# Loading three weight matrices by row tiles instead of column halves, beside a stream of expert rows

## The chip, the cores and the metric

One core of a Trainium2 chip (trn2) runs the whole program. The metric is the device time of one execution in microseconds (us). All arithmetic is in float32.

## The reference

The input is 256 tokens of width 1024. A first block has two layers, a second block one. What matters here is the first block, whose feed-forward part (PEER) gives every token 128 experts (8 heads, 16 each), each a row of two tables:

```python
for i in range(DEPTH):                      # 2 layers
    mix = mlstm_mixer(x, ...) if i == 0 else mla_mixer(x, w_dq, ..., w_out, ...)
    x = layer_norm(DN_ALPHA * x + mix, ...)
    x = layer_norm(DN_ALPHA * x + peer_ffn(x, w_q, sub_keys, u, v), ...)
    x = x + sigmoid(x @ ple_w_gate[i]) * (p[i] @ ple_w_proj[i])

def peer_ffn(x, w_q, sub_keys, u, v):
    q = (xt @ w_q).reshape(T, 8, 2, 128)
    s = einsum('thcd,hcnd->thcn', q, sub_keys)
    s1, i1 = top_k(s[:, :, 0], 16)
    s2, i2 = top_k(s[:, :, 1], 16)
    top_s, top_pos = top_k(s1[..., :, None] + s2[..., None, :], 16)
    gates = softmax(top_s)
    act = gelu(einsum('thkd,td->thk', u[expert_idx], x))
    return einsum('thk,thkd->td', gates * act, v[expert_idx])
```

The second block (a sparse attention, a stick-breaking attention, a gated feed-forward) follows and is not touched.

## The kernel before

**Windows.** The 256 tokens are two blocks (tb 0 and 1) of 128, one token on each partition. A layer and a token block make a window, four in all (r = 0 to 3). In a window 128 expert rows a token are gathered. A row is 8 KB (its `u` and its `v`, 1024 numbers each), so one gather for 128 tokens (line 1040, on GpSimd's queue) brings 1 MB (2^20 bytes). There are eight buffers for such gathers in `arena`. The rows are treated in 64 groups of two. VectorE makes the dot product with x (L1710, `head`), ScalarE the gelu, VectorE multiplies by the gate (L1721, `coef`), ScalarE scales the `v` halves (L1092, `arena<-arena,coef`), and TensorE adds them up by transposes into two banks of PSUM (L513, `tail`). Only then is the buffer free (`row_free`), and GpSimd issues the gather that comes four groups later.

**Slots.** Between the groups each engine runs the rest of the model, cut into slots. `weave` (line 84) fixes by hand how many slots stand before which group: after group k, `ceil((k+1) * n / over)` of the n slots are done. The engines wait for one another by semaphores alone, and each works its own list in order. In window 0 these are the 41 slots of `first_slots`, which compute queries, scores and the choice of experts of the second token block, and end the choice of the first. In windows 1 and 2 they are the slots of `next_slots`: the sum of the window before and its normalisation (`sum_slots`), the gate (`ple_slots`), the attention projections (`mla_slots`), the attention (`attend`), its output matrix (`out_slots`), and the queries, scores and choice for layer 1 (`pq_slots`). There are 78 of them over 62 groups; the queries stand in slots `pq 0` to `pq 7`, the scores in four of `pq 3` to `pq 9`, and the choice of experts, on VectorE, in 20 slots from `CHOOSE_FROM = 5` on (`choose`: four units of two heads, five slots each). Window 3 has 17 slots, in the first 24 groups.

**Weights.** `ring` has NW = 4 buffers of 2 MB (16 KB on each partition). `take` assigns them in turn as the TensorE part of the program asks for matrices. The one SyncE queue issues the loads in that same order (line 992), each when the load four before it in the ring is used up (`rec["done"]`). A matrix of 1024 rows is loaded by halves of 512 columns (`rows`, line 331): all eight row tiles of 128 rows, in runs of 512 numbers, 2 KB. So one load is enough for one finished sum: `tok` and `pq_half` open a bank of PSUM, add over the eight row tiles and close it.

## Time and profile before

| what | value |
|---|---|
| median of 3 runs | 2321.8 us (2319.48 to 2323.9) |
| the profiled execution: its own time | 2322.97 us |
| the profiled execution: its span in the trace | 2321.0 us |
| busy: PE, DVE, ACT, POOL | 74%, 53%, 38%, 27% of the span |
| mean DMA rate over the span | 321 GB/s |
| packets and bytes of the gathers' queue (q0) | 74720, 539.80 MB |
| packets and bytes of SyncE's queue (q1) | 92288, 202.55 MB |
| the four windows, as the text cuts them | 205 to 579, to 981, to 1385, to 1713 us |

PE is TensorE, DVE VectorE, ACT ScalarE, POOL GpSimd, SP SyncE. The rate of the DMA engines is given as GB/s with MB of 10^6 bytes; "DMA share" is how busy the 16 engines are with packets, which says less than the rate, because a packet that takes long counts as busy too. An engine's idle time has a releaser, the event that ended it. The chain of waits is followed back from the last instruction.

### The profile page before, as it was taken

The numbers are of one execution on the slowest core, as the hardware profiler recorded it, in microseconds if no ns is written. First come the engines' busy times: TensorE is split into PE (matmuls) and PEld (weight loads), VectorE is DVE, ScalarE is ACT, GpSimd is POOL, SyncE is SP. The second block draws the span as 40 slices with busy tenths as digits, with TensorE's granted clock in tenths as the row PEclk, the third lists the DMA queues.
The fourth block names the chain that finished last, engine by engine and source line by source line (L and its number), as shares of the span: only waits on it lengthen the run. The fifth ranks groups of instructions, "written<-read, shape, count | busy, mean of one in ns | idle before, by whom it ended". The sixth has DMA issues, their size and how long they took to land.

```text
span 2321.0 us, 23416 instructions
## 1 busy us (share of the span) xinstructions
PE 1725.9 (74%) x8852; PEld 1383.2 (60%) x8852; DVE 1227.5 (53%) x3136; ACT 892.8 (38%) x1293; POOL 621.4 (27%) x587
## 2 busy tenths in 40 slices
PE   8996854555777785576878557555668799989998
PEld 5456744454556575555668455445557677758863
DVE  3646786876545569754556975455532346520001
ACT  1111554555545544544553455444441035410000
POOL 1001443344433333343242344345440000000000
PEclk9998976777888886788888778777789699999999
DMA  7637999999999999999999999999974552344340
GB/s 273 229 127 308 384 400 413 413 397 422 391 417 413 416 415 408 400 390 416 413 417 415 407 370 409 416 421 421 421 289 163 202 197 109 109 145 145 109 181 36
DMA packets 167696, 744.49 MB, mean 321 GB/s; under 512 B 11312, under 2 KB 18032, under 8 KB 100256
## 3 DMA queue, kind: packets, MB, share of 16 engines
q0 software_dynamic: 74720, 539.80, 56.7%
q1 hardware_dynamic: 92288, 202.55, 23.8%
q8 instruction: 70, 1.15, 0.2%
q10 hardware_dynamic: 576, 0.66, 0.1%
q14 instruction: 42, 0.34, 0.0%
HBM read 741.91 MB, written 1.05 MB: 320 GB/s over the span
## 4 chain that ended last, share of the span: by engine, by line
PE 45%; DMA 29%; DVE 13%; ACT 5%; POOL 4%; issue 3%; another core or an unknown queue 1%; SPq 0%; DVEq 0%; POOLq 0%
PE bank L295 36%; DMA arena<-in_uv,eidx 26%; PE bank L513 9%; DVE arena L1710 4%; POOL arena L1040 3%; ACT arena L1092 3%; DMA ring<-in_peer_w_q 2%; DVE y_tok L1643 1%; DVE y_tok L1639 1%; DVE y_tok L1676 1%; DVE y_tok L1677 1%; DVE y_tok L1673 1%; ACT L1092 1%; DMA ring<-in_cmp_w_k 1%
## 5 line engine op out<-in xcount | busy, mean ns | idle before, releaser
L513 PE MATMUL bank<-ident,arena 128*128 128x128 f32 x4096 | 696.9, 339 | 471.3 <-ACT arena L1092 471.1
L513 PEld LDWEIGHTS bank<-ident,arena 128*128 128x128 f32 x4096 | 615.9, 178 | 556.1 <-ACT arena L1092 543.2
L1040 POOL DMA_INDIRECT arena<-in_uv,eidx x512 | 587.0, 1147 | 1085.6 <-PE bank L513 828.4
L1710 DVE CUSTOM_DVE_ANT_0 arena<-arena,x_tok 128x1024 f32<-128x1024 f32 x512 | 622.2, 1224 | 440.7 <-DMA arena<-in_uv,eidx 437.2
L1092 ACT ACTIVATE arena<-arena,coef 128x1024 f32<-128x1024 f32 x512 | 560.0, 1141 | 265.1 <-DVE coef L1721 260.1
L295 PE MATMUL bank<-xT,ring 128*128 128x256 f32 (+2 forms) x2528 | 459.0, 344 | 48.0 <-DMA ring<-in_peer_w_q 31.6
L295 PEld LDWEIGHTS bank<-xT,ring 128*128 128x128 f32 (+1 forms) x2528 | 405.8, 196 | 94.7 <-issue 31.7
L1092 ACT ACTIVATE glu<-dots 128x2 f32<-128x2 f32 x256 | 52.0, 203 | 432.7 <-DVE dots L1710 419.3
L295 PE MATMUL bank<-ring,xT 128*128 128x512 f32 (+4 forms) x480 | 188.0, 547 | 1.0 <-DVE xT L2091 1.0
L1092 ACT ACTIVATE arena<-bank 128x256 f32<-128x256 f32 (+5 forms) x84 | 35.9, 432 | 317.0 <-PE bank L295 315.8
L295 PEld LDWEIGHTS bank<-ring,xT 128*128 128x128 f32 x480 | 89.5, 199 | 87.0 <-issue 81.4
L1092 ACT ACT_TABLE_LOAD x95 | 121.9, 1283 | 2.7 <-PEq L2174 0.8
L295 PE MATMUL bank<-ring,arena 128*128 128x512 f32 x240 | 103.5, 593 | 1.6 <-ACT arena L1092 1.0
L2113 DVE TENSOR_TENSOR arena<-arena,bank 128x256 f32<-128x256 f32 x22 | 9.3, 421 | 150.8 <-PE bank L295 150.8
L1092 ACT ACTIVATE work_region<-bank 128x512 f32<-128x512 f32 (+3 forms) x80 | 38.6, 502 | 112.2 <-PE bank L295 80.7
L295 PEld LDWEIGHTS bank<-ring,arena 128*128 128x128 f32 x240 | 45.4, 190 | 58.7 <-issue 57.6
L1721 DVE TENSOR_TENSOR coef<-glu,gate 128x2 f32<-128x2 f32 x256 | 41.0, 160 | 69.7 <-ACT glu L1092 66.6
L1083 POOL TENSOR_SCALAR work_region<-work_region 128x384 f32<-128x384 f32 x8 | 9.3, 1169 | 242.8 <-DVEq L2025 242.7
L1092 ACT ACTIVATE sdv<-var 128x1 f32<-128x1 f32 (+2 forms) x17 | 3.5, 204 | 179.4 <-DVE var L1908 139.6
L1492 DVE SCALAR_TENSOR_TENSOR ring<-ring,silu_cT 128x512 f32<-128x512 f32 x84 | 63.2, 752 | 3.0
L295 PE MATMUL bank<-ring,work_region 128*128 128x128 f32 (+1 forms) x208 | 55.2, 412 | 1.1 <-issue 0.7
L2100 DVE TENSOR_TENSOR y_tok<-bank,arena 128x512 f32<-128x512 f32 x8 | 5.5, 690 | 93.8 <-PE bank L295 93.8
(234 smaller groups left out, 1212.5 us busy)
## 6 DMA issues: line engine op xcount, KB each, us to landing
ring<-in_peer_w_q SPq DMA_DIRECT2D x16, 2048.0 KB, 23.2
ring<-in_w_ada SPq DMA_DIRECT2D x12, 2048.0 KB
ring<-in_w_in_2r SPq DMA_DIRECT2D x10, 2048.0 KB, 10.6
ring<-in_ple_w_gate SPq DMA_DIRECT2D x8, 2048.0 KB, 40.4
ring<-in_a_w_in SPq DMA_DIRECT2D x6, 2048.0 KB, 10.7
ring<-in_w_ffn_gate SPq DMA_DIRECT2D x5, 2048.0 KB
ring<-in_w_ffn_up SPq DMA_DIRECT2D x5, 2048.0 KB, 9.8
ring<-in_w_ffn_down SPq DMA_DIRECT2D x5, 2048.0 KB, 9.2
```

The lines of the kernel that those rows point to most:

```text
L295: return nc.tensor.matmul(o, l, r, start=start, stop=stop)
L513: ins = nc.tensor.matmul(bank(f"pe{l}_{tb}_{c // 4}")[:, (c % 4) * P:(c % 4 + 1) * P], gath[:, s, D + c * P:D + (c + 1) * P], ident[:, :], ...
L1040: pool.indirect_dma_start(gath[:, i % SLOTS, :], None, a["uv"], bass.IndirectOffsetOnAxis(ap=eidx[:, tb, i:i + 1], axis=0)).then_inc(sem(f ...
L1092: return nc.scalar.activation(o, i, fn, **kw)
L1492: ins = v.scalar_tensor_tensor(w[:, k, :], w[:, k, :], scT[:, k:k + 1], w[:, k - 1, :], ALU.mult, ALU.add)
L1639: step.go(v.max(vals[:, i, lo:lo + 8], s[:, i, :]))
L1643: step.go(v.max_index(idx[:, i, lo:lo + 8], vals[:, i, lo:lo + 8], s[:, i, :]))
L1673: step(v.tensor_tensor(eq, p12f[:, e, :, :].unsqueeze(3).broadcast_to([P, UH, 16, 16]), iota16[:, :].unsqueeze(1).unsqueeze(1).broadcast_t ...
L1676: step(v.tensor_tensor(eq, eq, i4[:, :, e, :].unsqueeze(2).broadcast_to([P, UH, 16, 16]), ALU.mult))
L1677: step(v.tensor_reduce(i12[:, e, :, :], eq, AX, ALU.add))
L1710: v.tensor_tensor_reduce(out=gath[:, s, 0:D], in0=gath[:, s, 0:D], in1=xt[:, tb, :], scale=1.0, scalar=0.0, op0=ALU.mult, op1=ALU.add, acc ...
L1721: v.tensor_tensor(coef[:, s:s + GRP], glu[:, s:s + GRP], gate[:, tb, k * GRP:(k + 1) * GRP], ALU.mult).then_inc(sem("coef"), 1)
```

## The change

Three matrices are loaded in another shape, in the windows and in the piece of `ple_slots` behind them: the query matrix `peer_w_q` in all but the first use (12 loads), `ple_w_gate` (8 loads) and `b_w_out` (4 loads). The number of loads and their 2 MB stay. `deep(w, k0, n)` takes n whole row tiles: 4 tiles of 1024 columns (runs of 4 KB) of the gate and output matrices, 2 tiles of 2048 columns (runs of 8 KB) of the query matrix. One load is then a part of every sum: `half_tok` runs slots 0a, 1a, 0b, 1b (both column halves over the first four row tiles, then over the last four), with two banks open from 0a on, and `pq_deep` keeps four banks open over the four loads and closes them all in slot 7. Part loads are released by semaphores of their own. Since all four query sums end in slot 7, the evacuations on ScalarE move to slot `pq 8`, the scores to `pq 9` to `pq 12`, and `CHOOSE_FROM` from 5 to 11, which makes `PQ_SLOTS` 33 instead of 27 and `next_slots` 84 slots over the same 62 groups. In `first_slots` queries stay in slots 2 to 9, scores go from 5, 7, 11, 16 to 12, 13, 14, 16; the choice stays where it was.

```diff
-CHOOSE_FROM = 5
+CHOOSE_FROM = 11
...
+        def deep(w, k0, n):
+            return w[k0 * P:(k0 + n) * P, :].rearrange("(k p) n -> p k n", p=P)
+
+        def half_tok(name, src, w, ts, part, half):
+            o = open_(name) if part == 0 else bank(name)
+            for k in range(4):
+                ins = mm(o[:, :], src[:, 4 * part + k, ts], w[:, k, half * 512:half * 512 + 512],
+                         part == 0 and k == 0, part == 1 and k == 3)
+            if part == 1:
+                close(ins, name)
+            elif half == 1:
+                ins.then_inc(sem("first_half"), 1)
+                nhalf[0] += 1
...
+        def pq_deep(l, tb, i):
+            part, side = i // 2, i % 2
+            if side == 0:
+                key_w["d"] = take(deep(a["peer_w_q"][l], part * 2, 2), 2, 2048)
+            w, rec = key_w["d"]
+            for j in (2 * side, 2 * side + 1):
+                nm = f"pq{l}_{tb}_{j}"
+                if part == 0:
+                    open_(nm)
+                    held.add(place[nm][0])
+                for e in range(4):
+                    for k in range(2):
+                        ins = mm(bank(nm)[:, e * P:(e + 1) * P], w[:, k, (4 * j + e) * P:(4 * j + e + 1) * P],
+                                 xT[:, 2 * part + k, cols(tb)], part == 0 and k == 0 and e == 0,
+                                 part == 3 and k == 1 and e == 3)
+                if part == 3:
+                    close(ins, nm)
+                    held.discard(place[nm][0])
+            if side == 1:
+                if part == 3:
+                    last_use(rec, nm)
+                else:
+                    ins.then_inc(sem("pq_part"), 1)
+                    npart[0] += 1
+                    rec["done"] = (sem("pq_part"), npart[0])
...
-            for half in range(2):
-                w, rec = take(rows(a["ple_w_gate"][l], half * 512, 512), KC, 512)
-                tok(f"pg{l}_{tb}_{half}", xT, w, cols(tb), 512, KC, ks=range(0, 4))
-                yield f"gate {half}a"
-                tok(f"pg{l}_{tb}_{half}", xT, w, cols(tb), 512, KC, ks=range(4, 8))
-                last_use(rec, f"pg{l}_{tb}_{half}")
-                yield f"gate {half}b"
+            for part in range(2):
+                w, rec = take(deep(a["ple_w_gate"][l], part * 4, 4), 4, D)
+                for half in range(2):
+                    half_tok(f"pg{l}_{tb}_{half}", xT, w, cols(tb), part, half)
+                    if half == 1:
+                        used(rec, f"pg{l}_{tb}_1", part)
+                    yield f"gate {half}{'ab'[part]}"
...
                 if i < 8:
-                    pq_half(l, tb, i // 2, i % 2)
-                if i % 2 == 1 and 0 <= (i - 3) // 2 < 4:
-                    scores(l, tb, (i - 3) // 2)
+                    pq_deep(l, tb, i)
+                if 9 <= i < 13:
+                    scores(l, tb, i - 9)
```

**The loads, on SyncE.** This is SyncE's list for the second half of window 1 and for what window 2 needs first. `in_b_w_out` is the output matrix, `in_peer_w_q` the queries', `in_keysT` the sub-keys of the scores, `in_pT_wp` and `in_ple_w_gate` belong to the gate, `in_kv_w_down_r` to the attention's projections. Before:

```order
L992 DMA ring<-in_b_w_out 128x8x512 x2
L992 DMA ring<-in_peer_w_q 128x8x512 x2
L992 DMA ring<-in_keysT 128x2048
L992 DMA ring<-in_peer_w_q 128x8x512 x2
L997 DMA lnp<-in_lnp 128x2048
L992 DMA ring<-in_pT_wp 128x2x1280
L992 DMA ring<-in_ple_w_gate 128x8x512 x2
L992 DMA ring<-in_kv_w_down_r 128x8x512
```

and now:

```order
L1039 DMA ring<-in_b_w_out 128x4x1024 x2
L1039 DMA ring<-in_peer_w_q 128x2x2048 x4
L1044 DMA lnp<-in_lnp 128x2048
L1039 DMA ring<-in_keysT 128x2048
L1039 DMA ring<-in_pT_wp 128x2x1280
L1039 DMA ring<-in_ple_w_gate 128x4x1024 x2
L1039 DMA ring<-in_kv_w_down_r 128x8x512
```

The sub-keys now stand behind all four query loads. With four ring buffers, the first gate load waits for the third query load to be used (slot `pq 5`) instead of for the sub-keys (slot `pq 9`), and the second for the fourth (`pq 7`).

**The queries, on TensorE.** This is the same stage of window 1 on TensorE. `bank<-xT,ring` are the queries, `bank<-ring,work_region` 128x128 the scores, `bank<-ident,arena` the groups of expert rows (16 transposes each). Before:

```order
L295 MATMUL bank<-xT,ring 128x128 x32
L295 MATMUL bank<-ring,work_region 128x128 x4
L513 MATMUL bank<-ident,arena 128x128 x16
L295 MATMUL bank<-xT,ring 128x128 x16
L513 MATMUL bank<-ident,arena 128x128 x16
L295 MATMUL bank<-xT,ring 128x128 x16
L295 MATMUL bank<-ring,work_region 128x128 x4
L513 MATMUL bank<-ident,arena 128x128 x16
```

and now:

```order
L295 MATMUL bank<-xT,ring 128x128 x16
L561 MATMUL bank<-ident,arena 128x128 x16
L295 MATMUL bank<-xT,ring 128x128 x32
L561 MATMUL bank<-ident,arena 128x128 x32
L295 MATMUL bank<-ring,work_region 128x128 x4
L561 MATMUL bank<-ident,arena 128x128 x16
L295 MATMUL bank<-ring,work_region 128x128 x8
```

The queries are no longer mixed with scores; all eight slots stand before two plain groups of rows, and the scores come behind.

## Rows read from the trace of the kernel before

**Rows 1.** Busy time and DMA rate of the four windows and what follows
```profile
core 0: us, PE busy (x) PEld busy (x) DVE busy (x) ACT busy (x) POOL busy (x), PEclk, DMA share, GB/s
205.00:579.00 374.00, 213.04 (x1315) 194.73 (x1316) 279.65 (x814) 184.26 (x232) 144.17 (x126) 0.76 1.00 405
579.00:981.00 402.00, 283.00 (x1694) 241.64 (x1693) 251.24 (x652) 198.11 (x274) 143.77 (x129) 0.81 1.01 408
981.00:1385.00 404.00, 290.30 (x1709) 244.43 (x1709) 253.84 (x653) 199.56 (x275) 143.53 (x129) 0.82 1.00 404
...
1713.00:2321.00 608.00, 555.29 (x2286) 415.42 (x2286) 170.95 (x393) 120.96 (x259) 12.19 (x14) 0.93 0.40 143
```
**Rows 2.** DMA queues, 1500 to 1700 us: gathers alone
```profile
DMA packets 11561, 84.24 MB, mean 421 GB/s; under 512 B 1284, under 2 KB 1284, under 8 KB 1284
```
**Rows 3.** GB/s in 40 slices, 1810 to 1910 us: loads in 2 KB runs alone
```profile
GB/s 378 289 24 0 0 0 10 278 320 388 263 0 15 295 404 388 389 388 385 253 6 0 278 406 155 0 0 7 0 0 53 400 399 387 387 387 387 387 387 185
```
**Rows 4.** GB/s in 40 slices, 2225 to 2321 us: loads in 4 KB runs alone
```profile
GB/s 418 196 36 348 418 408 418 119 0 0 193 420 261 0 0 20 316 101 0 0 0 0 7 0 0 0 0 0 0 0 0 0 0 0 0 0 142 77 0 218
```
**Rows 5.** DMA queues, 1100 to 1180 us: gathers and 2 KB loads together
```profile
DMA packets 7178, 33.03 MB, mean 413 GB/s; under 512 B 442, under 2 KB 442, under 8 KB 4051
...
q0 software_dynamic: 3509, 25.59, 77.3%
q1 hardware_dynamic: 3665, 7.39, 24.6%
```
**Rows 6.** Start of window 0, TensorE, in order of time
```profile
223.16 16.44 PE L295 MATMUL bank<-xT,ring 128*128 128x128 f32 x128 [21.07 <-DMA ring<-in_peer_w_q]
...
240.33 1.91 PE L513 MATMUL bank<-ident,arena 128*128 128x128 f32 x16
```
**Rows 7.** Start of window 0, GpSimd: the first gather that needs a freed buffer
```profile
242.51 1.46 POOL L1040 DMA_INDIRECT arena<-in_uv,eidx  x1 [39.08 <-PE bank L513]
```
**Rows 8.** Start of window 0: TensorE busy, clock, DMA share, GB/s
```profile
215.00:240.00 25.00, 16.84 (x134) 0.76 1.04 392
240.00:255.00 15.00, 15.00 (x138) 1.00 0.94 328
```
**Rows 9.** Query slots of window 1, TensorE, in order of time
```profile
853.37 3.74 PE L295 MATMUL bank<-xT,ring 128*128 128x128 f32 x32
856.94 1.06 PE L295 MATMUL bank<-ring,work_region 128*128 128x128 f32 x8
857.83 1.92 PE L513 MATMUL bank<-ident,arena 128*128 128x128 f32 x16
865.11 5.62 PE L295 MATMUL bank<-xT,ring 128*128 128x128 f32 x32 [5.36 <-DMA ring<-in_peer_w_q]
```
**Rows 10.** The choice of window 1, VectorE: two group starts, one unit apart
```profile
880.21 1.22 DVE L1710 CUSTOM_DVE_ANT_0 arena<-arena,x_tok 128x1024 f32<-128x1024 f32 x1
...
882.50 0.87 DVE L1639 MAX8 y_tok<-work_region 128x8 f32<-128x128 f32 x4
...
906.49 1.23 DVE L1710 CUSTOM_DVE_ANT_0 arena<-arena,x_tok 128x1024 f32<-128x1024 f32 x1
```
**Rows 11.** The 16 groups of the choice, windows 1 and 2, by engine
```profile
846.00:960.00 114.00, 69.08 (x429) 63.94 (x427) 101.81 (x346) 50.12 (x65) 34.93 (x34) 0.72 1.01 410
1248.00:1364.00 116.00, 68.01 (x432) 63.06 (x430) 101.69 (x347) 50.17 (x65) 37.45 (x34) 0.75 0.99 397
```
**Rows 12.** Slices about the end of the choice, windows 1 and 2
```profile
940.00:960.00 20.00, 9.96 (x47) 8.58 (x45) 18.86 (x61) 7.19 (x10) 5.99 (x7) 0.57 1.00 408
960.00:980.00 20.00, 13.30 (x84) 11.46 (x85) 11.93 (x26) 14.14 (x17) 10.43 (x10) 0.87 0.95 378
...
1340.00:1360.00 20.00, 9.97 (x54) 8.91 (x53) 19.41 (x78) 10.18 (x13) 6.01 (x6) 0.76 0.98 377
1360.00:1380.00 20.00, 12.49 (x73) 10.61 (x72) 14.23 (x31) 12.57 (x16) 10.25 (x9) 0.73 0.84 315
```
**Rows 13.** The normalisation in window 1: VectorE's wait, GpSimd's, the slice
```profile
595.25 0.16 DVE L1451 RECIPROCAL rstd<-sdv 128x1 f32<-128x1 f32 x1 [1.78 <-ACT sdv L1092]
...
604.88 1.85 POOL L1040 DMA_INDIRECT arena<-in_uv,eidx  x1 [7.95 <-PE bank L513]
...
600.00:620.00 20.00, 19.07 (x93) 14.19 (x94) 10.89 (x22) 11.33 (x15) 7.97 (x8) 0.85 0.89 342
```

More of the change, by code:

```diff
@@ L65 @@
 SUM_SLOTS = ("sum", "move", "turn", "stats", "sqrt", "apply")
-PLE_SLOTS = ("turn x", "move x", "gate 0a", "gate 0b", "gate 1a", "gate 1b", "product", "add")
+PLE_SLOTS = ("turn x", "move x", "gate 0a", "gate 1a", "gate 0b", "gate 1b", "product", "add")
 MLA_SLOTS = ("turn x", "move x", "ckv", "cq a", "cq b", "kr", "rms", "rms sqrt", "rms scale", "turn c", "move c", "kn",
@@ L70 @@
 ATT_SLOTS = NA + 7
-OUT_SLOTS = ("out 0a", "out 0b", "out 1a", "out 1b", "add", "sqrt", "apply")
+OUT_SLOTS = ("out 0a", "out 1a", "out 0b", "out 1b", "add", "sqrt", "apply")
 USTEPS = 5
-CHOOSE_FROM = 5
+CHOOSE_FROM = 11
 PQ_SLOTS = CHOOSE_FROM + USTEPS * UNITS + 2
@@ L297, in _ @@
         nw = [0]
+        nhalf = [0]
         def take(src, kc, n, p=P):
@@ L338, in feat, with used @@
             return ins
+        def deep(w, k0, n):
[10 more added lines that the diff above has]
+                nhalf[0] += 1
+        def used(rec, name, part):
+            if part == 0:
+                rec["done"] = (sem("first_half"), nhalf[0])
+            else:
+                last_use(rec, name)
         def featT(name, w, src, wc, kc, m=P):
@@ L483, in scores @@
                 last_use(rec, nm)
+        def pq_deep(l, tb, i):
[5 more added lines that the diff above has]
+                nm = f"pq{l}_{tb}_{j}"
+                if part == 0:
+                    open_(nm)
[11 more added lines that the diff above has]
+                    last_use(rec, nm)
+                else:
+                    ins.then_inc(sem("pq_part"), 1)
+                    npart[0] += 1
+                    rec["done"] = (sem("pq_part"), npart[0])
+        npart = [0]
         transposes("xT1", xt, KC, 0, x_ready[0], X_MIX)
@@ L689, in out_slots @@
                 moved(pe, f"lO_{tb}_{g}")
-            for half in range(2):
-                w, rec = take(rows(a["b_w_out"][0], half * 512, 512), KC, 512)
-                nm = f"mix1_{tb}_{half}"
-                tok(nm, M["oT"], w, slice(0, P), 512, KC, ks=range(0, 4))
-                yield f"out {half}a"
-                tok(nm, M["oT"], w, slice(0, P), 512, KC, ks=range(4, 8))
-                last_use(rec, nm)
-                yield f"out {half}b"
+            for part in range(2):
+                w, rec = take(deep(a["b_w_out"][0], part * 4, 4), 4, D)
+                for half in range(2):
+                    half_tok(f"mix1_{tb}_{half}", M["oT"], w, slice(0, P), part, half)
+                    if half == 1:
+                        used(rec, f"mix1_{tb}_1", part)
+                    yield f"out {half}{'ab'[part]}"
             yield "add"
@@ L722, in first_slots @@
                 if 2 <= i < 10:
-                    pq_half(0, 1, (i - 2) // 2, i % 2)
-                for j, at in enumerate((5, 7, 11, 16)):
+                    pq_deep(0, 1, i - 2)
+                for j, at in enumerate((12, 13, 14, 16)):
                     if i == at:
@@ L1201, in ple_slots @@
             yield "gate 0a"
+            yield "gate 1a"
             yield "gate 0b"
             gate(0)
-            yield "gate 1a"
             yield "gate 1b"
@@ L1262, in out_slots @@
             yield "out 0a"
+            yield "out 1a"
             yield "out 0b"
-            yield "out 1a"
             yield "out 1b"
@@ L1276, in pq_slots @@
             for i in range(PQ_SLOTS):
-                if i % 2 == 0 and 0 <= (i - 2) // 2 < 4:
-                    queries(l, tb, (i - 2) // 2)
-                if i % 2 == 0 and 0 <= (i - 4) // 2 < 4:
-                    scores(l, tb, (i - 4) // 2)
+                if i == 8:
+                    for j in range(4):
+                        queries(l, tb, j)
+                if 10 <= i < 14:
+                    scores(l, tb, i - 10)
                 m = (i - CHOOSE_FROM - USTEPS) // USTEPS
@@ L1290, in first_slots @@
                     evac_T("xT1", xT, 1)
-                if i in (4, 6, 8, 10):
-                    queries(0, 1, (i - 4) // 2)
-                for j, at in enumerate((6, 8, 12, 17)):
+                if i in (10, 11):
+                    for j in (2 * (i - 10), 2 * (i - 10) + 1):
+                        queries(0, 1, j)
+                for j, at in enumerate((13, 14, 15, 17)):
                     if i == at:
@@ L1747, in ple_slots @@
             yield "gate 0a"
+            yield "gate 1a"
             yield "gate 0b"
-            yield "gate 1a"
+            yield "gate 1b"
             product(0)
-            yield "gate 1b"
             yield "product"
@@ L1832, in out_slots @@
             yield "out 0a"
+            yield "out 1a"
             yield "out 0b"
             residual("mix1", tb, 0)
-            yield "out 1a"
             yield "out 1b"
```

## The prediction

> **What bounds the kernel now.** I read first the table of busy time by window [rows 1]. From 205 to 1713 us the DMA rate lies between 404 and 408 GB/s in windows 0 to 2, while no compute engine is busy for more than three quarters of the time. Behind 1713 us the rate is 143 and TensorE works 555 of 608 us; the change touches nothing there but a few slots at its start. Next I looked for what the DMA engines can do at most. Where gathers run alone the rate is 421 GB/s [rows 2]. One gather of 1.0486 MB therefore takes 2.49 us and a group of two 4.98 us. So the 64 groups of a window need 319 us, and the weights fill most of what is left of window 1's 402. The windows are bound by DMA, less the places where the rate falls. Those I looked for in slices and in the order of time, and three matter:
>
> - **The start of window 0.** TensorE waits 21.07 us for the first query load, then works off queries before its first group at 240.33 [rows 6]. GpSimd had its eight gathers issued and waited 39.08 us for a freed buffer [rows 7]. The rate is 392 and then 328 GB/s [rows 8].
> - **The normalisation in windows 1 and 2.** VectorE waits 1.78 us for a square root, GpSimd 7.95 us for a buffer, and the slice shows 342 GB/s [rows 13].
> - **The choice of experts in windows 1 and 2.** In 846 to 960 us, 16 groups with four units of choice, VectorE is busy 101.81 of 114 us, in window 2 101.69 of 116 [rows 11]. From 880 us on it does not wait at all: one unit and four groups take 26.3 us [rows 10], while DMA needs 19.9 us for four groups. Until then DMA stays busy only because gate and projection weights for the next window fill the gap. The slices at the end show what is lost: 408 and 378 in window 1, 377 and 315 in window 2 [rows 12].
>
> **The runs.** Of the loads that change, 12 are query loads (2 KB to 8 KB runs) and 12 gate and output loads (2 KB to 4 KB). Each is 2.097 MB, so 25.2 MB of each kind. Alone, 2 KB runs reach 387 GB/s [rows 3] and 4 KB runs 418, 408, 418, about 415 [rows 4]. For 8 KB runs from SyncE's queue there is no stretch alone; the nearest row is that of the gathers, whose rows are 8 KB too, 421. That the price holds beside gathers follows from a mixed stretch [rows 5]: 25.59 MB of gathers would take 60.8 of the 80 us, so 7.39 MB of 2 KB loads took 19.2 us, 385 GB/s. Query loads then go from 65.0 to 59.8 us in all, the others from 65.0 to 60.6: **-9.6 us**. The bounds are -10.5 (all at 421) and 0 (see the rule below).
>
> The rate of the 2 KB loads is what decides this term, and the row says that they cost 8% more time a byte than gathers [rows 3, 2]. The Trainium skill says the contrary: in "DMA: Bandwidth & Descriptors", Specifications, transfers of 512 bytes and more run at line rate. By that rule this term would be nothing; it is the third rival below. The trace disagrees so far, with 387 against 421 GB/s.
>
> **The share.** In the mixed stretch the two queues get packets one for one, 3509 against 3665 [rows 5], so a 2 KB load gets a fifth of the rate and an 8 KB load would get half. A query load, which waits in front of TensorE today, lands in some 10 us instead of 25. TensorE's wait of 5.36 us for one at 865 us [rows 9] (and a like one in window 2) goes. I cost this at nothing by itself: DMA is saturated in that wait, and what a load gains the gathers lose. If this cover is not there, up to 5 us a window are gained.
>
> At the start of window 0 it does count. All four query loads are now in front of the sub-keys, and with half the rate two of them have landed by about 225 us, when TensorE can run its lead slots. ScalarE no longer stands in its lead slots waiting to evacuate a query bank. TensorE's first group comes near 232 us, eight before 240.33 [rows 6], while the gathers and loads issued at once last until 245. The hole from 240 to 255, 15 us at 328 instead of 421 GB/s [rows 8], is 3.3 us: **-3.3 us** (bounds -5, with the part before 240, and 0).
>
> **The order of slots.** Six more slots stand over the same 62 groups, 1.35 a group instead of 1.26. TensorE's work does not change: a query slot is 3.74 us, a score 1.06, a group 1.9 [rows 9], and the eight query slots with 5.9 groups take 40 us, while DMA needs 29 for the groups and 13 for 5.5 MB of loads beside them. They are level; nothing is added. What is late next is the choice. It began three slots before the last query, on a VectorE that had time to spare while TensorE and DMA were full: the first unit's 34 us from 846 to 880 are 8 us longer than the bare 26. Now it begins in group 45, behind the queries, with nothing else to hide in, and the gate loads for the next window have moved ahead of it: the first is released in query slot 5, not by the last score, the second in slot 7.
>
> So I make up the account of the 15 groups of choice now. VectorE needs the 101.8 us of sixteen groups [rows 11], less one group of 2.4 (two products, 880.21 to 882.50 [rows 10], and the multiplication by the gate), with small gaps 101 us. DMA needs 74.7 us for 15 groups. Gathers can run ahead into free buffers, in the old stretch by two rows (34 gathers were issued in it for 16 groups); I take three, 7.5 us. The second gate load and the projections' load add 10.3 us. That leaves DMA idle for 8.5 us; with the first load partly in it less, with the second out of it more. I take 9. Before, from the slices against 421 GB/s, window 1 lost 0.6 + 2.0 = 2.7 us and window 2 2.1 + 5.0 = 7.1 [rows 12]. The difference is 6.3 + 1.9: **+8.2 us**. The bounds are -6 (both gate loads still in it and a fourth row ahead, idle 2 us each) and about +20 (both ahead of it, idle 15 each), or +34 if gathers cannot run ahead at all.
>
> **Small parts.** With the denser slots the square root of the normalisation (slot 4) falls in the group before its use (slot 5); in windows 1 and 2 VectorE's 1.78 us wait goes, while ScalarE's scaling of one group comes some 1.5 us later. The hole of 3.8 us (342 instead of 421 for 20 us [rows 13]) shrinks by about 1 each: **-2 us** (bounds -4 and +2). A gate load's gain in the idle part of the choice is no gain: **+0.7 us**. The gate's first half is closed a slot later, but its evacuation and product still have a slot before they are needed, and behind window 3 the last matmul comes at the same time: 0. Four banks held open leave two to rotate, in slots that open no other: 0. The semaphores added are on instructions that exist: 0.
>
> **Sum.** -9.6 - 3.3 + 8.2 - 2 + 0.7 = -6.0 us on the profiled execution's 2322.97 us (span 2321.0), that is 2317.0. The median of the runs, 2321.8, is 1.2 lower, and so I forecast **2315.8 us**. A measurement of this kernel can tell a difference of about 0.2%, 4.6 us, from none.
>
> **The rivals.**
>
> *The choice costs nothing more* (chance 0.20). If the gathers run far enough ahead and the gate loads still reach into the choice, its term is 0 instead of +8.2: 2307.6 us. For it: window 1 loses only 2.7 us there today. Against it: the bare VectorE time exceeds the gathers' by 26 us in each window.
>
> *The choice runs dry* (0.22; slower). VectorE is the bound for 101 us in both windows, the gate loads are both gone by group 45, and the gathers find only some 7.5 us of free buffers. DMA idles 15 to 20 us each time instead of 2.7 and 7.1, which costs 20 to 30 us against gains of 14.2 (9.6 + 3.3 + 2 - 0.7): 2328 to 2338, 2330 as the likeliest. The sign turns where the two idle times together pass 24 us; beyond 29 it can be measured. For it: the first gate load is released near group 41 and gets a third of the rate, so it may well be landed by 45. Against it: behind the choice full buffers let the engines catch some of it up, since their own work on a group is less than DMA's 4.98 us.
>
> *The longer runs save nothing* (0.16). If a packet is cut or paid for in another way than by its run, or the page's rule holds, the first term and the small +0.7 are gone: -3.3 + 8.2 - 2 = +2.9, 2324.7 us. Against it: gathers with 8 KB rows and loads with 4 KB runs both run faster than 387 GB/s [rows 2, 4].
>
> *The forecast* has 0.42, with a range of its own of 2310 to 2321.
>
> **How the numbers follow.** Faster by over 0.2% means below 2317.2: two thirds of the forecast's chance (0.27), nearly all of the first rival's (0.19), a little of the third's (0.01): 0.47. Slower means above 2326.4: most of the second (0.18) and some of the third (0.05) and of the others: 0.25. The rest, 0.28, lies within. For the range I leave out the lower half of the first rival and the upper part of the second: 2306 to 2331.
>
> **What would show it.** The mean rate in mixed stretches such as 1100 to 1180 us should rise from 413 to 418 or more, with about one packet of a load for one of the gathers, and a query load should land in 10 to 15 us. In window 0 the first transposes of rows should start by about 232 us and the rate should stay above 410 up to 255. TensorE's waits for query loads in windows 1 and 2 should be gone. From about group 45 of windows 1 and 2, VectorE should be busy over 95% for some 100 us, without waiting for gathers, and towards its end the DMA rate should fall to between 350 and 400, more than before. If the rate holds at 410 there, the first rival is right; if it falls to 350 for 50 us and more, the second. The forecast is wrong altogether if VectorE waits for gathers in the choice, or if a new wait on TensorE, for ScalarE's evacuation of four query banks at once, shows up between queries and scores.

## The result, and the profile after

The changed kernel takes **2345.36 us** (median of 5 runs, 2342.71 to 2349.62) against 2321.8: a ratio of 1.0107, with a 95% interval of 1.0094 to 1.0121. That is 24 us slower where 6 us faster was forecast, and above the whole range of the prediction. The profiled execution, 2349.62 us (span 2347.7), is the slowest of the five, so its rows show some 4 us more than the median.

First the table by window, from the same ends of the windows as [rows 1], here 205, 578, 995 and 1413 us (the last row is what follows window 3). Columns: busy us of PE, PEld, DVE, ACT, POOL, granted clock, DMA share, GB/s.

```profile
205.00:578.00 373.00, 218.37 (x1314) 200.54 (x1315) 277.02 (x800) 179.88 (x226) 145.02 (x126) 0.75 1.00 406
578.00:995.00 417.00, 282.39 (x1698) 240.17 (x1698) 250.86 (x653) 198.21 (x275) 144.22 (x130) 0.82 0.98 394
995.00:1413.00 418.00, 283.72 (x1705) 235.73 (x1704) 253.59 (x653) 199.61 (x274) 145.91 (x128) 0.83 0.96 389
...
1740.00:2347.00 607.00, 555.22 (x2286) 415.39 (x2286) 170.97 (x393) 120.52 (x258) 11.63 (x12) 0.93 0.40 143
```

The whole loss lies in windows 1 and 2: 417 and 418 us instead of 402 and 404. No engine has more to do (VectorE 250.86 us, before 251.24). What fell is the rate, from 408 and 404 to 394 and 389 GB/s. Where it fell the slices show, with the same columns:

```profile
740.00:760.00 20.00, 14.70 (x75) 13.64 (x76) 12.18 (x32) 17.70 (x30) 4.69 (x5) 0.70 0.94 379
760.00:780.00 20.00, 14.83 (x85) 11.55 (x84) 10.14 (x21) 11.31 (x19) 10.84 (x10) 0.91 0.93 368
864.00:980.00 116.00, 58.48 (x296) 52.95 (x296) 103.96 (x355) 53.30 (x67) 35.64 (x33) 0.66 0.91 353
1282.00:1400.00 118.00, 56.19 (x299) 49.48 (x298) 103.85 (x352) 53.60 (x67) 37.37 (x35) 0.71 0.88 343
880.00:900.00 20.00, 9.74 (x55) 8.73 (x54) 19.42 (x61) 8.35 (x12) 6.17 (x6) 0.76 1.02 416
900.00:920.00 20.00, 10.89 (x55) 9.33 (x54) 19.38 (x74) 9.62 (x12) 7.58 (x6) 0.60 0.91 359
920.00:940.00 20.00, 8.34 (x43) 7.52 (x44) 19.42 (x70) 9.97 (x12) 6.07 (x6) 0.66 0.86 315
940.00:960.00 20.00, 8.05 (x42) 7.33 (x41) 19.32 (x71) 9.02 (x11) 6.86 (x6) 0.74 0.82 312
960.00:980.00 20.00, 11.99 (x64) 10.76 (x62) 17.67 (x49) 10.21 (x13) 6.06 (x7) 0.57 0.83 310
1160.00:1180.00 20.00, 14.59 (x75) 11.91 (x74) 12.41 (x30) 16.79 (x30) 6.23 (x6) 0.79 0.86 333
```

- **The choice of experts.** VectorE is busy 19.4 of every 20 us, and behind 900 us the rate is 359, 315, 312 and 310 GB/s. Against 421, that is 18.4 us of idle DMA in window 1, and 21.6 in window 2 (298, 299, 322 and 310 from 1320 to 1400 us), where before it was 2.7 and 7.1 [rows 12]. Such a figure is an estimate: the time that the missing bytes would have taken at the 421 GB/s of [rows 2].
- **The attention slots**, 740 to 780 us in window 1 and 1160 to 1200 in window 2: 379 and 368, then 333 and 379 GB/s, which is 4.5 and 6.2 us. Before, the rate was 413 and 416 GB/s there. In 736 to 780 us GpSimd waited 24.9 us for freed buffers, but it waited 23.4 us there before as well: the gathers were held back just as long, and what is missing now is the loads that moved meanwhile.

What SyncE's queue moved says why. The queues in 864 to 980 us, first before, then after (packets, MB, share of the engines' time):

```profile
q0 software_dynamic: 5262, 38.30, 80.5%
q1 hardware_dynamic: 3519, 8.47, 19.2%
```

```profile
q0 software_dynamic: 5053, 36.74, 81.3%
q1 hardware_dynamic: 1556, 4.14, 9.2%
```

Half of the loads that moved during the choice are no longer there. They moved earlier: from the window's start to group 44 the queue brought 20.07 MB before and 25.22 MB after, in window 1. One reason is the order: SyncE's issues of the gate loads, first before, then after, come 36 us sooner, ahead of group 44 at 864 us.

```profile
881.72 1.01 SPq L992 DMA_DIRECT2D ring<-in_ple_w_gate  x2
```

```profile
845.79 9.26 SPq L1039 DMA_DIRECT2D ring<-in_ple_w_gate  x2
```

The other is the speed of a load. In 712 to 724 us a query load in 8 KB runs moves beside the gathers:

```profile
DMA packets 713, 5.06 MB, mean 422 GB/s; under 512 B 71, under 2 KB 71, under 8 KB 120
...
q0 software_dynamic: 353, 2.56, 51.5%
q1 hardware_dynamic: 360, 2.49, 50.0%
```

Packets go one for one, 353 against 360, as before (536 against 511 in the same stretch), but now a load's packet is as long as a gather's, so the load takes half of the rate instead of a fifth. The gathers get the other half, and the groups behind them come later: group 44's gate multiplication stands 286 us after the window's start, 277 before.

The start of window 0, to be held against [rows 6] and [rows 8]: TensorE in order of time, then two slices.

```profile
214.35 17.07 PE L295 MATMUL bank<-xT,ring 128*128 128x128 f32 x128 [13.34 <-DMA ring<-in_peer_w_q]
231.25 1.91 PE L561 MATMUL bank<-ident,arena 128*128 128x128 f32 x16
```

```profile
215.00:240.00 25.00, 25.00 (x207) 25.00 (x207) 22.47 (x75) 11.79 (x15) 3.76 (x3) 0.91 1.01 420
240.00:255.00 15.00, 9.63 (x75) 9.39 (x73) 3.86 (x7) 2.97 (x4) 5.64 (x6) 0.89 1.02 419
```

The window starts earlier by 9 us, at 420 instead of 392 and 328 GB/s, yet it ends at 578 as before (579): from 380 to 540 us the rate is 395 instead of 409. Other kernels below with the same start keep part of the gain and end the window at 570 to 575.

### The profile page after: what moved, and what is told of

It is laid out like the page before. It is cut to its first block, busy times and chain, and to the rows that moved or that the text cites. A ratio compares the mean times of both kernels' runs of the same rounds, so it can differ in the third digit from the quotient of the medians.

```text
span 2347.7 us, 23401 instructions
## 1 busy us (share of the span) xinstructions
PE 1723.7 (73%) x8852; PEld 1378.3 (59%) x8852; DVE 1226.9 (52%) x3136; ACT 893.4 (38%) x1293; POOL 622.8 (27%) x587
## 4 chain that ended last, share of the span: by engine, by line
PE 47%; DMA 27%; DVE 16%; ACT 4%; POOL 3%; issue 2%; SPq 0%; DVEq 0%; ACTq 0%; POOLq 0%
PE bank L295 37%; DMA arena<-in_uv,eidx 26%; PE bank L561 9%; DVE arena L1759 5%; ACT arena L1139 3%; POOL arena L1087 3%; DVE y_tok L1692 2%; DVE y_tok L1688 1%; DVE y_tok L1725 1%; DVE y_tok L1726 1%; DVE y_tok L1722 1%; DMA ring<-in_peer_w_q 1%; DMA ring<-in_cmp_w_k 0%; PE bank L380 0%; ACT L1139 0%
## 5 line engine op out<-in xcount | busy, mean ns | idle before, releaser
L2149 DVE TENSOR_TENSOR y_tok<-bank,arena 128x512 f32<-128x512 f32 x8 | 5.5, 690 | 93.8 <-PE bank L295 93.8
## 6 DMA issues: line engine op xcount, KB each, us to landing
ring<-in_peer_w_q SPq DMA_DIRECT2D x16, 2048.0 KB, 14.7
```

## The experiments

Fourteen kernels ran in five batches. Each was timed against the kernel before on the same chip (its medians: 2321.94, 2323.12, 2323.24, 2323.43, 2321.55 us). "MB to group 44" is what SyncE's queue moved from the start of window 1 until group 44, "in the choice" from there to group 59.

| kernel | us | ratio, 95% interval | MB to 44 / in the choice, GB/s in it |
|---|---|---|---|
| before | 2321.8 | | 20.07 / 9.29, 409 |
| the change | 2345.36 | 1.0107 [1.0094, 1.0121] | 25.22 / 4.14, 362 |
| e1_late_choice | 2336.89 | 1.0050 [1.0031, 1.0070] | 23.06 / 6.30, 390 |
| e2_gate_out_only | 2330.20 | 1.0026 [1.0013, 1.0039] | 20.05 / 9.31, 394 |
| e3_queries_only | 2330.78 | 1.0040 [1.0025, 1.0054] | 24.02 / 5.34, 373 |
| e4_packed_8k | 2330.88 | 1.0038 [1.0025, 1.0051] | 21.91 / 7.45, 402 |
| e5_after_2k_pieces | 2340.33 | 1.0079 [1.0063, 1.0096] | 24.60 / 4.76, 373 |
| e6_keys_early | 2328.85 | 1.0027 [1.0013, 1.0040] | 23.07 / 6.29, 391 |
| e8_packed_paced | 2319.49 | 0.9993 [0.9977, 1.0009] | 21.76 / 7.60, 415 |
| e9_after_paced | 2328.93 | 1.0019 [1.0006, 1.0032] | 21.76 / 7.60, 394 |
| e10_packed_held_back | **2312.27** | 0.9945 [0.9931, 0.9958] | 21.76 / 7.60, 411 |
| e11_before_paced | 2319.88 | 0.9984 [0.9975, 0.9993] | 20.09 / 9.27, 407 |
| e12_before_held_back | 2322.07 | 0.9996 [0.9986, 1.0005] | 20.17 / 9.19, 399 |
| e13_sums_open_all_held | 2323.64 | 1.0006 [0.9990, 1.0021] | 21.76 / 7.60, 401 |
| e14_packed_held_late_choice | 2326.98 | 1.0017 [1.0002, 1.0031] | 21.76 / 7.60, 396 |
| e15_held_longer | 2312.48 | 0.9955 [0.9939, 0.9972] | 21.76 / 6.85, 398 |

Some kernels spread widely (e8 from 2312.89 to 2329.16 us, e13 from 2317.96 to 2334.66), so of steps between kernels only differences of several microseconds count. The steps named below are differences of medians; the ratios give the same order with other sizes (e1's 15 us is 12 by its ratio, and 7 to 16 by the interval). The rows of e5 and e8 are from their fastest executions, 2332.68 and 2312.89 us, some 7 us under their medians.

**e1_late_choice**: the kernel before, with the choice begun at slot `pq 11`.

```diff
-CHOOSE_FROM = 5
+CHOOSE_FROM = 11
```

> The kernel before with CHOOSE_FROM = 11 and nothing else: loads, their order and the query sums stay, only the slots are denser and the choice comes six slots later. Theory A (the slots decide): the choice stands bare behind the queries, so most of the loss is here already; the choice stretch of windows 1 and 2 shows a DMA rate of 300 to 380 GB/s and the time is 8 to 20 us above before. It should be less than the change's 24 us, since the gate loads here still wait for the sub-keys and so still fall into the choice. Theory B (the loads decide: long packets take the gathers' share, and the open sums stall TensorE): the time stays within 4 us of before.

It brings the six more slots with it (84 instead of 78) and costs some 15 us by itself, with every load still in 2 KB runs. The denser slots also carry 3 MB of loads from the choice to the time ahead of group 44 (table), so this run changes both when the choice begins and what moves in it. The last slice of the choice (same columns) stands at 335 GB/s, where it was 408 [rows 12]:

```profile
940.00:960.00 20.00, 8.88 (x48) 7.82 (x48) 19.42 (x77) 8.47 (x10) 6.15 (x6) 0.74 0.87 335
```

**e2_gate_out_only** and **e3_queries_only**: the change for one kind of matrix alone. e2 has `half_tok` for gate and output and leaves queries and choice as before; e3 has `pq_deep` with the late choice and leaves gate and output as before.

> Of the change only the gate and output matrices (4 KB runs, two sums open); the query matrix, its slots and the choice are as before. Theory A: with the slots unchanged only the transfers' price is left, 25 MB at 415 instead of 387 GB/s, so 2 to 5 us faster than before. Theory B: long packets alone disturb the gathers, so 3 to 12 us slower than before.

> Of the change only the query matrix (8 KB runs, four sums open, choice from slot 11); gate and output matrices as before. Theory A: nearly the whole loss, 20 to 30 us slower than before, and slightly slower than the change itself. Theory B, if the gate and output loads do the harm: half the loss or less, below 12 us.

8 and 9 us slower; the sum of both is 17 and not 24. Theory A fails in both: e2 was to be faster, e3 20 to 30 us slower. e2 has as many MB in the choice as the kernel before, 9.31, but the longer runs bring them at its beginning: in 880 to 900 us SyncE's queue moves 3.17 MB, before 1.80, and in 940 to 960 us none, before 0.91. The rate of that last slice is 357 instead of 408 GB/s. So it counts not only how much moves in the choice but how long it lasts. e3 contains e1's late choice (15 us), so its query loads give some 6 us back. The missing 7 us are probably where both meet, which no run isolates: the hole in the attention slots is absent from e1, e3 and e5 and only hinted at in e2 (389 GB/s from 1160 to 1180 us). It opens where the output and the query loads in front of it are both long (the change, e4, e6, e8, e9).

**e4_packed_8k**: before's sums, slots and order of loads, but the matrices lie packed in memory, so that a half of 512 columns comes in runs of 8 KB (queries) and 4 KB (gate, output).

```diff
+        def packed(w, j):
+            v = w[j].rearrange("g p n -> p g n")
+            return v, (w.shape[1], w.shape[3])
...
-                w, rec = take(rows(a["ple_w_gate"][l], half * 512, 512), KC, 512)
+                v, shape = packed(a["ple_w_gate_b"][l], half)
+                w, rec = take(v, KC, 512, shape=shape)
```

> The kernel before, with its sums, slots and order of loads, but the three matrices packed on the host into blocks, so that the same column halves are read in runs of 8 KB (queries) and 4 KB (gate, output). It measures the runs by themselves. Theory A: the gain I forecast for them without the choice's loss: 6 to 13 us faster than before (9.6 for the rate, and up to 3 at the start of window 0). Theory B: if loads in long packets land early and leave DMA idle where an engine is the bound, the gain is given back: within 3 us of before or slower.

This is the change without its open sums, its slots and its late choice: nothing but longer runs, and it is 9 us slower than before. So longer runs alone do harm here.

**e5_after_2k_pieces**: the change with each load issued in pieces of 512 columns, back to 2 KB runs.

```diff
+                m = r["n"] // r["pieces"]
+                for c0 in range(0, r["n"], m):
+                    sp.dma_start(dst[:, :, c0:c0 + m], r["src"][:, :, c0:c0 + m]).then_inc(slot_loaded[r["slot"]], 16)
```

> The changed kernel, every one of its row-tile loads issued as pieces of 512 columns (four for a query load, two for a gate or output load), so that runs are 2 KB again while sums, slots, order and buffers are those of the change. Theory A (order and slots decide; the runs are a small gain): rate 387 instead of 415 to 421 GB/s for these bytes, so up to 10 us slower than the change, 2345 to 2355. Theory B (a load in long packets takes more of the rate, so it lands before it is needed, in the stretch that DMA bounds, and is missing in the choice): the change's loads now trickle, q1 brings more of its bytes behind group 44, and the time falls by 4 to 10 us, to 2335 to 2341, near the kernel with the late choice alone (15 us above before).

The hole in the attention slots is gone (412 and 417 GB/s), and some 5 us with it. What stays, 18 us, is the order, the late choice and the open sums; e13 and e14 below find no cost of the sums.

**e6_keys_early**: the change, with the sub-keys taken in slot `pq 3` of windows 1 and 2, ahead of the last query load, so that the first gate load waits for the last score instead of for `pq 5`.

```diff
+                if i == 3:
+                    key_w["k"] = take(a["keysT"][l].unsqueeze(1), 1, 2048)
```

> The changed kernel with the sub-keys taken in query slot 3 of windows 1 and 2, as before, so that the first gate load waits again for the last score (slot 12), and both gate loads, and what follows, fall into the choice. Theory B (bytes moved out of the choice are what costs): q1 brings 8 MB or more in the choice instead of 4.1, the rate there rises from 352 to 362 up to about 390, group 44 comes 5 us or more earlier in each window; 8 to 18 us faster than the change, 2327 to 2337. Theory A' (the loss is the bare choice and the denser slots, whatever DMA brings meanwhile): within 4 us of the change.

16 us of the 24 come back from one load's place in the list. 6.29 MB move in the choice instead of 4.14, at 391 GB/s instead of 362. Group 44 comes 4 us earlier in each window, not 5 or more.

**e8_packed_paced** and **e9_after_paced**: e4 and the change, with SyncE made to wait, for the four loads that the next window needs first, until group 44, 47, 50 or 53 has freed its buffers.

```diff
+        def paced(w, step):
+            if w not in (1, 2):
+                return None
+            return sem("row_free"), SLOTS + w * PAIRS + GRP * ((44, 47, 50, 53)[step] + 1)
...
+                if r.get("after"):
+                    sp.wait_ge(*r["after"])
```

> The packed kernel (before's slots, 8 and 4 KB runs) with SyncE held back: in windows 1 and 2 the loads for the next window are issued only when groups 44, 47, 50 and 53 have freed their buffers, so that they are spread over the choice. Theory B: early landing is what ate the gain of the long runs, so the rate in the choice rises from 382 to 402 up to 405 or more and the time falls from 2331 to 2310 to 2320, below before. Rival (long packets disturb the gathers' latency wherever they run): within 3 us of the packed kernel's 2331.

> The changed kernel with the same holding back of the next window's loads (groups 44, 47, 50, 53). Theory B: the 8 to 10 MB are back in the choice, group 44 comes as early as before or earlier, 10 to 20 us faster than the change, 2325 to 2335; what is left above before is that the choice begins one group later and has no query slots to hide in. Rival: within 4 us of the change.

An added wait makes the packed kernel 11 us and the change 16 us faster. Nothing else differs: same matrices, same runs, same slots. e8's choice runs at 415 GB/s. What it leaves is the hole in the attention.

**e10_packed_held_back**: e8, and the first two query loads of windows 1 and 2 held back as well.

```diff
+        def held_back(l, tb, j):
+            if l != 1 or j > 1:
+                return None
+            return sem("row_free"), SLOTS + (tb + 1) * PAIRS + GRP * ((24, 27)[j] + 1)
```

> The packed kernel with pacing (2319.5 us), and in windows 1 and 2 the first two query loads also held back: the first until group 24 has freed its buffer, the second until group 27 has (they were issued at 706 and 712 us, together, before group 21's slots and 30 us ahead of the hole; now some 20 and 35 us later). Theory (what counts is that a load is left to move where dependent slots or VectorE hold the gathers back): the hole of 740 to 780 us and that of 1160 to 1180 us (349, 370 and 308 GB/s) shrink to over 395, group 44 comes 3 to 4 us earlier in each window, and the time is 2310 to 2316 us, under before. Rival (the dependent attention slots hold the groups by TensorE and ScalarE, whatever moves meanwhile; the loads only move the same idle time): 2317 to 2322 us. Rival (the query slots then wait for their loads): over 2324 us, with a wait for peer_w_q ahead of the query slots.

Both holes close. 740 to 780 and 1160 to 1180 us in e8, then in e10:

```profile
740.00:780.00 40.00, 26.73 (x145) 23.54 (x146) 22.09 (x54) 29.50 (x51) 14.26 (x12) 0.67 0.90 359
1160.00:1180.00 20.00, 15.69 (x108) 14.94 (x108) 12.80 (x30) 17.98 (x28) 8.20 (x8) 0.83 0.81 308
```

```profile
740.00:780.00 40.00, 27.07 (x150) 23.23 (x149) 21.40 (x50) 25.46 (x45) 15.29 (x13) 0.72 1.01 421
1160.00:1180.00 20.00, 15.82 (x120) 14.36 (x119) 9.10 (x18) 13.02 (x21) 9.09 (x9) 0.95 1.01 423
```

SyncE's issues in e10 show the two holds: the first query load at 729.28 us instead of 705.77, and gate and projections behind one another through the choice.

```profile
729.28 25.07 SPq L1017 DMA_DIRECT2D ring<-in_peer_w_q_b  x2
...
854.82 0.37 SPq L1017 DMA_DIRECT2D ring<-in_pT_wp  x1
877.55 20.25 SPq L1017 DMA_DIRECT2D ring<-in_ple_w_gate_b  x2
915.62 0.37 SPq L1017 DMA_DIRECT2D ring<-in_kv_w_down_r  x1
```

The choice, group 44 to group 59, windows 1 and 2:

```profile
851.00:952.00 101.00, 58.36 (x338) 52.87 (x337) 96.10 (x323) 46.87 (x60) 32.89 (x30) 0.71 1.00 411
1252.00:1353.00 101.00, 59.52 (x351) 53.91 (x349) 95.39 (x319) 46.68 (x59) 32.42 (x31) 0.73 1.00 408
```

2312.27 us is the best of all, 0.55% under the kernel before.

**e11_before_paced** and **e12_before_held_back**: the same waits in the kernel before, with its 2 KB runs; first `paced` alone, then `held_back` too.

> The kernel before, runs of 2 KB, with the same pacing of pT_wp, the two gate loads and the compressed kv load (after groups 44, 47, 50, 53 of windows 1 and 2). Theory (short runs already trickle into the stretch of the choice, by themselves): 2318 to 2326 us, no change within 0.2%. Rival (pacing is worth 11 to 16 us by itself, as it gave the long-run kernels): 2306 to 2311 us.

> The paced kernel before (2 KB runs, 2319.9 us), and its first two query loads of windows 1 and 2 held back until groups 24 and 27 are freed, word for word what brought the packed kernel from 2319.5 to 2312.3 us. Theory (a load of short runs moves at about a fifth of the rate, so it can't be started late: two loads of 2 MB issued at 729 and 754 us are not both there by the first keys, at 794): no hole to fill at 740 to 780 us, the query slots wait some 10 to 20 us a window for peer_w_q, dependent groups come later, and the time is 2322 to 2340 us. Rival (what gained was the holding back as such, long or short runs alike): 2311 to 2317 us; then long runs are worth nothing and the loads' times everything.

Paced, the 2 KB kernel gains 0.16%, at the edge of what can be told. Held back, it gains nothing, and my reason for it was wrong: the query slots do not wait longer for their loads. TensorE waits 5.3 and 5.6 us for one in windows 1 and 2, and 5.4 and 5.1 in the kernel before (none in e10). The queries' median time to landing is 27.6 us there and 14.2 in e10, by their profile pages. The rate of 740 to 780 us was 412 GB/s already: the 2 KB loads had filled the hole without help. The pair is worth most as a yardstick. e12 and e10 have the same slots and the same waits and differ in the runs alone: 9.8 us by the medians, 12 by the ratios. (The packed blocks also lie together in memory; no run parts this from the length of the runs.)

**e13_sums_open_all_held**: the change with all three repairs (e6, `paced`, `held_back`).

> The change itself (four query sums open, choice from slot 11) with the three repairs together: sub-keys taken ahead of the last query load (alone 2328.9 us), the loads for the next window paced (alone 2328.9), and the first two query loads held back as in the packed kernel at 2312.3 us. Theory (each repair gives one stretch its loads back, what is left is the late choice, bare of its cover): 2315 to 2322 us, the choice at 385 to 400 GB/s and the hole of 740 to 780 us over 395. Rival (sums open over four loads cost by themselves, whatever moves when): 2326 to 2332 us. Rival (all of the change's loss was when loads moved): 2309 to 2314 us, as the packed kernel.

2323.64 us lies between the theory's 2315 to 2322 and the rival's 2326 to 2332. The loss is gone (1.0006), a gain is not there, and 11 us separate it from e10. The hole of 740 to 780 us is closed (409 GB/s), but there are new ones ahead of the held-back query loads: 365 GB/s in 720 to 760 us and 361 in 1120 to 1160.

**e14_packed_held_late_choice** and **e15_held_longer**: e10 with the choice at `pq 11`, and e10 with the next window's loads after groups 44, 48, 52 and 56.

```diff
-            return sem("row_free"), SLOTS + w * PAIRS + GRP * ((44, 47, 50, 53)[step] + 1)
+            return sem("row_free"), SLOTS + w * PAIRS + GRP * ((44, 48, 52, 56)[step] + 1)
```

> The best kernel so far (packed matrices, both kinds of load held back, 2312.3 us), with the choice begun from query slot 11 instead of 5 and nothing else. The change itself with all three repairs (2323.6 us) differs from that kernel by its open sums, its slots and this late choice. Theory (what is left of the change's loss is the late choice, bare of its cover): 2320 to 2327 us, the choice at 385 to 400 GB/s instead of 411 and 408. Rival (the open sums and the denser slots cost what is left; with loads held back for it, a late choice costs nothing): 2310 to 2315 us, the choice over 405.

> The same best kernel with the loads for the next window spread further: after groups 44, 48, 52 and 56 instead of 44, 47, 50 and 53. Theory (a load left to move while VectorE holds the groups is worth what DMA would idle): the end of the choice and what follows, now 353 and 387 GB/s in 940 to 980 us and 322 and 398 in 1340 to 1380, rises by 20 and more, 2306 to 2311 us. Rival (the loads only shift the same idle time forward in the choice, or come late for the gate slots): 2311 to 2318 us.

With the late choice the best kernel is 14.7 us slower (2326.98), about as much as the kernel before (15), and the rate in the choice is 396 GB/s, as expected. But the two losses do not lie in the same places. In e14 about half is in the attention slots of window 2, ahead of the choice. 1120 to 1160 us in e10, then in e14:

```profile
1120.00:1160.00 40.00, 30.84 (x141) 22.02 (x142) 23.99 (x53) 25.03 (x39) 15.96 (x12) 0.77 0.99 410
```

```profile
1120.00:1160.00 40.00, 34.60 (x156) 25.95 (x156) 20.68 (x46) 25.13 (x41) 10.48 (x10) 0.72 0.82 317
```

That is 9.9 us of idle DMA instead of 1.0. In 1120 to 1140 us of e14 SyncE's queue moves nothing: the first query load waits for group 24 and is issued at 1141.39 us, in e10 at 1129.39. With the denser slots the attention slots come at earlier groups, and a wait that is fixed by the group lets the load go too late. Group 44 of window 2 comes 7 us later after the window's start than in e10 (285 against 278), and the two stretches from group 44 to 59 last 5 and 4 us longer. So e14 doesn't give the price of the late choice alone, and what part of e1's 15 us the denser slots have stays open too. Closed sums with the late choice stand at 2327 and open sums (e13) at 2324, both with such holes: open sums cost nothing that these runs can tell. In e15 the slices of 940 to 980 us rise as expected, from 353 and 387 GB/s in e10 to

```profile
940.00:960.00 20.00, 11.12 (x57) 9.90 (x58) 16.53 (x41) 12.05 (x14) 7.50 (x8) 0.66 1.02 412
960.00:980.00 20.00, 13.43 (x96) 11.74 (x96) 10.07 (x21) 10.65 (x14) 10.53 (x9) 0.91 1.01 418
980.00:1000.00 20.00, 10.04 (x57) 9.74 (x58) 15.37 (x30) 11.51 (x16) 6.84 (x6) 0.74 0.91 373
```

but the time stays at 2312.5. The last row, 421 in e10, and the choice, 398 instead of 411, pay for it: the idle time has only moved, as the rival said.

## Why the prediction was wrong

**"The runs": -9.6 us, about right in size, wrong in what it needs.** With both kinds of wait longer runs are worth 9.8 us (e10 against e12; 12 by the ratios). With the first kind alone they are worth nothing (e8 2319.49, e11 2319.88). In the change they moved while DMA was the bound in any case, and were missing where it was not. By themselves, in the order of before, they cost 9 us (e4). By the Trainium skill, "DMA: Bandwidth & Descriptors", Specifications, transfers of 512 bytes and more run at line rate. These 9.8 us do not agree with it, nor do 387 GB/s of loads in 2 KB runs against 415 in 4 KB runs and 421 of gathers with 8 KB rows [rows 2, 3, 4]; but this is not what made the prediction fail.

**"The share": "I cost this at nothing by itself". This is one of the two steps that failed.** The packets do go one for one, as I wrote, and 8 KB loads do get half. I called that neutral because DMA is saturated while the load waits. But the bytes of a window are fixed, so a load that lands sooner is missing later. A slow load in 2 KB runs had spread itself over the stretches where the gathers are held back by VectorE (the choice) or by slots that depend on one another (the attention). The fast one is gone by then. The price stands in e4: 9 us slower with nothing but longer runs, where the runs' own term was a gain of 9.6.

**"The order of slots": "They are level; nothing is added", and +8.2 us for the choice. This is the other, and the larger.** Forecast were 8.5 us of idle DMA from group 44 to 59 of window 1 (taken as 9). Measured:

```profile
864.00:973.00 109.00, 53.07 (x264) 47.97 (x264) 98.80 (x344) 46.45 (x60) 33.93 (x31) 0.66 0.93 362
```

The bytes were as forecast: gathers 35.30 MB (34.6 by the working), loads 4.14 MB (4.3), together 93.8 us at 421 GB/s. VectorE's work too, 98.80 us against 101. But the stretch lasts 109 us and not 101, because VectorE still waits 6.1 us for gathers in it, all before 879 us, while the choice is only getting under way; the rest is short waits and gaps. So 15.2 us are idle, and behind group 59 another 4 (273 GB/s from 973 to 985 us), where eight emptied buffers refill. My sum let VectorE's 101 us run without a pause from group 44 on. With the idle time of window 2 this term is +30 us (15.7 and 14.5) instead of +8.2. It is mis-sized by 22 us and accounts for most of the miss. Its two causes are both in my text as moves that I did not price apart: the late choice with its denser slots, 15 us by e1, and the gate loads released sooner, up to 16 us by e6. The two overlap, since both take loads out of the choice, and can't be added.

**Unforeseen: the hole in the attention slots**, 4.5 and 6.2 us, where before 0.8 and 0.5 were lost: +9.5. I had looked for stretches without DMA work in the trace of before, and there it was covered.

**"The start of window 0": -3.3 us.** The rows came as forecast: first transposes at 231.25 us (near 232), 420 and 419 GB/s. The gain did not survive in this execution. In e3, e4, e10 and e13, which start as early, window 0 ends at 572 to 573, some 6 us earlier. Why the change gives it back between 380 and 540 us was not tried.

**"Small parts".** The normalisation gained 4.6 us where 2 were forecast, with 4 as the bound: in window 1 its slice is at 392 instead of 342 GB/s, 2.4 us, and in window 2 the 40 us around it (990 to 1030 us before, 1005 to 1045 after) are at 401 instead of 378, 2.2 us.

**The rivals.** The second, "the choice runs dry", has the right direction and mechanism: idle 18.4 and 21.6 us for "15 to 20 each". Its 2328 to 2338 was still too low by 7, because it counted 3.3 us for window 0 that did not last, and knew nothing of the attention. The first rival ("costs nothing more") was named with the argument that settles it, a bare VectorE time 26 us longer than the gathers'; I gave it 0.20 all the same. The third, that longer runs save nothing, was refuted by e10 and e12. Of the signs of error that I named, TensorE's wait for ScalarE's evacuations is not what happened, and VectorE's waits for gathers stand only at the edge of the choice. TensorE's waits for query loads in windows 1 and 2 are gone, as I said, and a query load lands in 14.7 us (23.2 before), which did not help; the 350 to 400 GB/s that I named for the end of the choice were 310 to 315.

The sum with the terms as read from the profiled executions, the runs' term left as forecast: -9.6 (runs) + 30.2 (choice) + 9.5 (attention) - 4.6 (normalisation) + 0 (window 0) = +25.5, against 26.7 (2349.62 - 2322.97). It is an estimate, since each hole is turned into time at 421 GB/s.

## What to carry to other kernels

Where a stream of transfers bounds the time, the rest of the DMA traffic is also filler: ask of every load in which stretch it moves, and whether the engines hold the stream back there. Making a load faster, or releasing it sooner, takes that filler away; a wait on the issuing queue, tied to the stream's own progress, puts it back, and only with both did the longer runs pay (2312.3 us; neither the runs alone at 2330.9 nor the waits alone at 2319.9 did as much). Such a wait has to be set anew when the slots move: the same two groups, 24 and 27, closed the holes in e10 and left one of 9.9 us in e14. And a stage bound by another engine should begin while the stream is the bound: in e1, six slots later, with the denser slots that this brings, cost some 15 us.

## What was not expected of the hardware

- Where both queues had work, they shared by packets, whatever their length: 353 against 360 with 8 KB each, 536 against 511 with 8 and 2 KB. Within such a stretch an 8 KB load takes 2.49 of 5.06 MB, a 2 KB load 1.04 of 4.93. The length of a run sets the share of the rate more than it sets the rate (387 to 421 GB/s).
- DMA share says 1.02 beside 2 KB loads at 413 GB/s (before, 740 to 780 us) and 1.01 beside 8 KB loads at 421 (e10, the same stretch): it can't tell the two apart, the rate can.
